# Loading the latent step's first two weight chunks behind the last modulation chunks, and moving ScalarE's copies ahead of the top-k's exponentials

**Profiler page.** How to read it: one execution, slowest core, us unless ns; L and a number is a source line. 1 busy time by engine, 2 the same in 40 slices (tenths; PEclk the granted TensorE clock), 3 DMA queues, 4 the chain that set the end, 5 groups by cost and what they waited for, 6 DMA issues and landing times.

```text
span 2942.6 us, 22174 instructions
## 1 busy us (share of the span) xinstructions
PE 1522.3 (52%) x6664; PEld 669.6 (23%) x6664; DVE 1569.8 (53%) x4148; ACT 245.1 (8%) x555; POOL 1660.4 (56%) x1540
## 2 busy tenths in 40 slices
PE   4768655694332655553246796577420234441366
PEld 1426332271000321142001253246000000000011
DVE  0226785367886445446730486466778544445500
ACT  1211022010000020000000012101000000000000
POOL 0000655554776656566866555544577777777764
PEclk7869767796565776776667787788655556655667
DMA  6553997888999999999999797788797999999997
GB/s 256 218 225 143 373 367 257 329 339 311 332 362 413 415 412 400 386 374 373 336 357 406 273 403 283 293 301 343 277 335 286 372 359 368 364 369 350 367 345 277
DMA packets 241478, 981.84 MB, mean 334 GB/s; under 512 B 26744, under 2 KB 29176, under 8 KB 231376
## 3 DMA queue, kind: packets, MB, share of 16 engines
q0 software_dynamic: 221184, 805.40, 72.3%
q1 hardware_dynamic: 20176, 175.02, 14.7%
HBM read 977.08 MB, written 3.24 MB: 333 GB/s over the span
## 4 chain that ended last, share of the span: by engine, by line
PE 22%; issue 20%; DVE 20%; DMA 18%; POOL 14%; another core or an unknown queue 4%; ACT 1%; POOLq 0%; SPq 0%; DVEq 0%; ACTq 0%
PE acc L955 10%; POOL rows L658 6%; POOL work L658 6%; DMA rows<-peer_u_in,idx 6%; DMA rows<-peer_v_in,vidx 5%; DVE rows L1637 5%; DMA work<-peer_v_in,vidx 4%; PE psum L915 3%; PE psum L904 3%; POOL wring L658 2%; DVE work L1252 2%; DVE work L1637 1%; DVE work L1249 1%; PE psum L719 1%
## 5 line engine op out<-in xcount | busy, mean ns | idle before, releaser
L658 POOL DMA_INDIRECT rows<-peer_u_in,idx x496 | 559.1, 1127 | 623.6 <-DVE idx L1337 295.0
L1637 DVE CUSTOM_DVE_ANT_0 rows<-rows,hn 128x1024 f32<-128x1024 f32 x496 | 595.1, 1226 | 309.9 <-DMA rows<-peer_u_in,idx 256.2
L658 POOL DMA_INDIRECT rows<-peer_v_in,vidx x454 | 473.1, 1042 | 341.6 <-PE acc L955 173.6
L955 PE MATMUL acc<-rows,vw 128*32 128x512 f32 x1664 | 388.9, 891 | 452.1 <-DMA rows<-peer_v_in,vidx 279.0
L955 PE MATMUL acc<-work,vw 128*32 128x512 f32 x736 | 186.7, 840 | 349.0 <-DMA rows<-peer_v_in,vidx 150.9
L1637 DVE CUSTOM_DVE_ANT_0 work<-work,hn 128x1024 f32<-128x1024 f32 x208 | 250.7, 1224 | 178.3 <-DMA work<-peer_u_in,idx 161.5
L658 POOL DMA_INDIRECT work<-peer_v_in,vidx x242 | 255.1, 1054 | 156.9 <-issue 65.2
L658 POOL DMA_INDIRECT work<-peer_u_in,idx x208 | 234.7, 1128 | 83.4 <-issue 62.4
L955 PEld LDWEIGHTS acc<-rows,vw 128*32 128x32 f32 x1664 | 77.3, 142 | 682.8 <-issue 640.3
L719 PE MATMUL psum<-wring,work 128*128 128x512 f32 (+1 forms) x464 | 183.1, 552 | 21.0 <-DMA wring<-w_in_in 18.1
L915 PE MATMUL psum<-work,wring 128*128 128x256 f32 (+1 forms) x960 | 178.1, 349 | 10.2 <-issue 7.2
(11 more groups left out here) (214 smaller groups left out, 1724.8 us busy)
## 6 DMA issues: line engine op xcount, KB each, us to landing
wring<-mod_w_in SPq DMA_DIRECT2D x21, 2048.0 KB
wring<-w_in_in SPq DMA_DIRECT2D x18, 2048.0 KB
wring<-peer_wq_in SPq DMA_DIRECT2D x15, 2048.0 KB
wring<-w_out_in SPq DMA_DIRECT2D x7, 2048.0 KB
rows<-peer_u_in,idx POOLq DMA_INDIRECT x496
rows<-peer_v_in,vidx POOLq DMA_INDIRECT x454
work<-mod_w_in SPq DMA_DIRECT2D x3, 2048.0 KB, 7.2
wring<-w_in_in SPq DMA_DIRECT2D x4, 1056.0 KB
```

The source lines that it names most:

```text
L658: nc.gpsimd.indirect_dma_start(slots[slot_of[n]], None, table, bass.IndirectOffsetOnAxis(ap=at[:, col + r:col + r + 1], axis=0))\
L955: ins = mm(acc[half][QUAD * j:QUAD * (j + 1), :], w[:, at:at + QUAD], four[j][0][:, half * CHUNK:(half + 1) * CHUNK], start=(r == 0), stop ...
L1637: V.tensor_tensor_reduce(held, held, hn[n][:, :], 1.0, 0.0, ALU.mult, ALU.add, dots[:, dots_at(k, t) + r:dots_at(k, t) + r + 1]).then_inc( ...
```

**Starting point.**

- time, median of 3 runs: 2923.11 us (2922.36 to 2923.17)
- the profiled execution's own time: 2944.45 us
- its span in the trace: 2942.6 us
- VectorE, GpSimd and TensorE busy: 53%, 56% and 52% of the span
- DMA, mean over the span: 334 GB/s
- the two row tables (queue q0): 805.40 MB, 72.3% of the DMA engines' time
- all other loads and stores (queue q1): 175.02 MB, 14.7%

**Computes.**

```python
def trunk_layer(x, cond, lp, ...):           # once for context, once for latents, per layer
    sh1, sc1, g1, sh2, sc2, g2 = adaln(cond, lp["mod_w"], lp["mod_b"])   # silu(cond) @ mod_w + mod_b, 1024 x 6144
    mix, ... = token_mixers(modulate(x, norm1_w, sh1, sc1), ...)          # h @ w_in -> pool, SSD, attention -> @ w_out
    x = x + g1 * mix
    x = x + g2 * peer_ffn(modulate(x, norm2_w, sh2, sc2), lp)

def peer_ffn(h, lp):                          # per token: 8 heads x 16 picks of 16384 experts
    s = (h @ peer_wq) against peer_keys       # product keys, two top-16, then top-16 of their sums
    g = softmax(top_s)
    act = einsum("td,thkd->thk", h, u_tab[idx])
    return einsum("thk,thkd->td", gelu(act) * g, v_tab[idx])
```

**Modification.** SyncE issues the latent step's first two chunks right behind modulation chunks 10 and 11, ahead of the two row stores: for step 1 its chunks v (2048 KB) and xb1 (1056 KB), for step 3 its chunks q and k (2048 KB each). ScalarE does its part of the last two modulation chunks ahead of the wait for the top-k's difference and its exponentials, where it stood behind them. TensorE's, VectorE's and GpSimd's programs are the same, as are the chunks' order and places.

```diff
-            def modulation(layer, order):
+            def modulation(layer, order, following=()):
 ...
                 for j in order[:2]:
                     load_chunk("mod", layer, j)
+
+                for key in following:
+                    load_chunk(*key)
                 for i, j in enumerate(order):
 ...
+            def first_chunks(st):
+
+                return ("v", "xb1") if st.early else ("q", "k")
 ...
-                elif not st.early:
-                    load_chunk("q", k)
-                    load_chunk("k", k)
-                if k:
+                if not st.early and k:
                     load_chunk("v", k)
-                load_chunk("xb1", k)
+                if not st.early:
+                    load_chunk("xb1", k)
                 load_chunk("xb0", k)
 ...
                 if st.first:
-                    modulation(layer, MOD_ORDER[10:])
+                    modulation(layer, MOD_ORDER[10:], [(name, k + 1) for name in first_chunks(steps[k + 1])])
                     store_row(layer, MOD_ORDER[11])
                 gate2(st)
 ...
                     for i in range(8):
                         yield ("choose", t, i)
+                    modulate_at(st, "late")
                     act.wait_ge(*after("topk_diff", k, t))
                     A(st.L.best_v, st.L.best_v, ACT.Exp).then_inc(*mark("topk_exp", k, t))
                     yield ("exp", t)
-                modulate_at(st, "late")
```

**Effect.** Change in run time: +0.62%.

The change makes the kernel slower. Compared run by run on the same chips, the median went from 2937.45 to 2954.09 us (38 runs each); the ratio is 1.0062, with a 95% interval of 1.0045 to 1.0079, that is 18 us (13 to 23). The 2923.11 us named ahead of the prediction are the median of three of these 38 runs, so the profiled execution lies 7 us over the median of all and not 20.

What follows compares the result with a forecast made beforehand. The prediction took the gather's rows, in saturated DMA, to bound step 1's opening. Minus 9.5 us there plus 2.5 us lost in step 2 made minus 7 us, 2916 us; range 2907 to 2924 with 8 chances in 10.

Steps and rivals of the forecast that it cites:

- What bounds step 1's opening: Opening of step 1: the gather's rows set the pace; TensorE's 18.09 us wait for chunk v is worth less.
- The gain of 9.5 us in that stage: Step 1's opening: v and xb1 leave saturated DMA, 7.7 us at 410 GB/s, plus some 2 us from the slow first window.
- The exponentials of step 0, some 3 us later: Step 0's top-k: exponentials come some 3 us later, behind two modulation rows on ScalarE; rows in flight should cover that.
- The stall in step 2: Step 2: exponentials come behind ScalarE's last modulation copy, so gates and GpSimd's restart move from 1503.93 to about 1515.
- Most of it given back: Step 2: chunks q and k, 10 us at 410 GB/s, load within the gap, leaving 2.5 us lost.
- The strongest way to the other side: Step 2's stall grows to about 13 us, nothing given back, against a gain of 8 in step 1: 2928 us.

**Why the prediction was wrong.**

The prediction was a gain of 7 us. The kernel lost 18 us (13 to 23), and the main cause is ScalarE's new place, ahead of the exponentials. With the copies alone moved the kernel took 0.49% more than before (0.14% to 0.83%); with the loads alone early it took 0.28% less (0.59% less to 0.03% more). The two stages of the change lengthened, by 22.7 us together in the traces. The larger part is the end of step 2's top-k, from the difference to the gates, 15.1 us, where VectorE and GpSimd wait for exponentials that stand behind ScalarE's copies. With ScalarE's copies of step 2 alone put back behind the exponentials, that stage took 25.4 us, near the 24.8 of before, and the loss fell to 0.27% (0.01% less to 0.54% more). The other is the opening of step 1, from step 0's gates to the SSD's step sizes, where VectorE works through the last expert rows, 7.6 us; it takes both parts of the change: 72.5 us with the loads alone, 77.2 with the copies alone, 84.8 with both in step 0 alone, and 77.5 before.

1. **What bounds step 1's opening: right.** The prediction said that the expert rows set the pace there, and that TensorE's wait of 18 us for chunk v was worth little. TensorE did start v 29 us earlier, and the stage did not get shorter.

2. **The gain of 9.5 us in that stage: the failed step.** The prediction moved 3104 KB of chunks v and xb1 out of a stretch in which DMA is saturated, and took it that the stretch would then carry that much less. It looked only at the loads that the diff moves. The loads behind them are tied to the ring: each is issued when the matmuls that held its place are done. With v early, and TensorE's group sums (its last part of the modulation) early as well, the matmuls of the later chunk pz were done at 355.59 us instead of 382.18, and what waits for them, the latent band, the two chunks wo and three modulation vectors, 6656 KB, was issued 28.9 us ahead of the rows' end. Before, it was issued 4.8 us behind it, where VectorE needed no rows. So 3104 KB went out of the stretch and nearly 6656 KB came in; VectorE was busy for 5.76 of 20 us while DMA moved 421 GB/s. With one wait that holds the band and what follows it until the rows are through, the opening took 68.1 us, 9.4 us under the kernel before: the predicted size, under a condition that the change does not meet. At 410 GB/s, the prediction's rate, 6656 KB are an estimated 16.6 us, and that wait took off 16.7 (84.8 to 68.1). With v and xb1 early, the opening goes with how far ahead of the rows' end the band is issued: 28.9 to 35.3 us ahead in three runs (83.6 to 85.1 us), 6.6 us with the loads alone (72.5 us), behind it with the wait (68.1 us). The prediction also took it that no later stage swallows a difference here: from step 0's gates to those of step 1's first tile the runs with the longer opening took 453.7 to 462.1 us, those with the opening as before 442.9 to 447.4, so up to there it held.

3. **The exponentials of step 0, some 3 us later: wrong, and harmless.** ScalarE had its copies done at 297.72 us, and the exponentials started 0.04 us behind the difference that they take in.

4. **The stall in step 2: right in kind, too small.** The prediction moved GpSimd's restart by 11 us, since the exponentials now wait for TensorE, for ScalarE's copies and for a row's store. It moved by 15.1 us, counted from the top-k's difference. ScalarE's place alone cost 9.1 us; with the chunks q and k issued ahead of the store ScalarE waited 7.70 us for it, and the stall grew by another 6.0 us. A table load of 1.28 us also came onto the path, which the prediction did not count: before, it stood 131 us ahead of them, in ScalarE's idle time.

5. **Most of it given back: the second failed step.** The prediction booked 10 us of DMA time for step 3's first chunks, q and k, as a refill of the gap in which GpSimd issues no rows, and so lost only 2.5 us. From step 2's gates to the update of x by the gather's last tile the kernel took 148.1 us, against 148.0 before: nothing was given back in the whole change. Where q and k loaded early without that stall, the stretch took 142.7 us (in two runs), with the change in step 2 alone 143.5, and with those loads at their old place 144.8 to 148.1 in four executions. So at most some 4 us are there to be had, and the whole change did not get them.

The strongest way to the other side, as it was put, was 13 us more in step 2 with nothing given back, against a gain of 8 us in step 1. Its first half is nearly what happened (15.1 us). Its second half was booked as sure, though step 1 lost 7.6 us, and that is why it came to a loss of 5 us where 18 were measured.

From 359 to 382 us of the new kernel's trace, with these loads and rows both in flight, SyncE's queue moved 814 packets and the rows' queue 818; SyncE's were the larger ones (6.65 MB against 2.98), so the rows were left 32.2% of the engines' time. The Trainium skill ("DMA: Bandwidth & Descriptors", section "Queues, rings and completion order") states that each DMA engine goes round-robin between the queues that have work, packet by packet. The trace agrees, with 814 packets to 818.

With the loads behind them held back, the early loads shortened the opening to 68.1 us; with nothing held back it was 72.5 us with the loads alone and 85.1 in the whole change. The Trainium skill ("DMA: Bandwidth & Descriptors", section "Rules for kernel authors") advises to issue a DMA early and wait for it late. Here that paid off in the first two cases and not in the third.

What stays open: whether the loads alone make the kernel faster, since the interval of that run touches zero. The wait that holds the later loads was not tried on top of the loads alone. And with the copies alone moved, the band was issued 8.5 us ahead of the rows' end and the opening was as before (77.2 us); why that cost nothing is not shown.

**What to carry to other kernels.**

A load that goes ahead in a ring frees its place ahead, and everything behind it moves up as well: follow the ring on to the next stretch in which nobody needs DMA, and see which transfers leave that gap for the busy stretch. In this saturated stretch the prefetch was worth its bytes only with what follows held where it was. And before work is put ahead of an instruction on an engine with slack, list what that work waits for (another engine, a store, a table), because the instruction behind it now waits for all of that.

**What the runs showed of the hardware.**

Two DMA queues with work took turns by packets, and the queue with the larger packets had the larger share: from 365 to 372 us of the new kernel 164 packets of some 14.8 KB had 81.1% of the engines' time and 162 packets of some 3.6 KB had 20.4%.

A row's store of 4 KB, issued 4.7 us behind the first of two chunks of 2048 KB on the same queue, was what ScalarE waited 7.70 us for, and 7.46 and 7.23 us in two more runs with the chunks 4.7 and 6.5 us ahead. With the chunks 9.3 us ahead (step 2's copies put back) the wait was 4.18 us, and put down to TensorE. With no chunk ahead, ScalarE's wait at the same place was 1.98 us, and for TensorE, in the run with the copies alone; in the kernel before, where GpSimd had already restarted the rows, it was 4.63 us for the store.

A load of ScalarE's tables took 1.28 us; it started 0.02 us behind the instruction ahead of it, and the next started 0.01 us behind it (1528.11 to 1529.40). The Trainium skill ("ScalarE: Activation LUTs", section "What ACT_TABLE_LOAD costs") gives 1283 ns for the load, which agrees, and 1380 ns more for a drain, of which the trace shows nothing here.
